# A hybrid decoder layer on 8 cores: last sums in two quarters, turned inputs by two blocks, one weight unit split a head earlier

**Profiler page.** How to read it: one execution, slowest core, us unless ns; L and a number is a source line. 1 busy time by engine, 2 the same in 40 slices (tenths; PEclk the granted TensorE clock), 3 DMA queues, 4 the chain that set the end, 5 groups by cost and what they waited for, 6 DMA issues and landing times.

```text
span 935.4 us, 16159 instructions; the slowest of 8 cores (923.7 to 935.4 us)
## 1 busy us (share of the span) xinstructions
PE 871.4 (93%) x5072; PEld 737.6 (79%) x5072; DVE 624.9 (67%) x976; ACT 507.8 (54%) x910; POOL 62.4 (7%) x68
## 2 busy tenths in 40 slices
PE   5999999999999999999779999999899899979996
PEld 4887888888888888888668788987677698758884
DVE  5466564766748667575654656776796775678887
ACT  5255355554555445455443327546777756656774
POOL 0020020200202002020020000001220000000000
PEclk9999799999999999999979999999999999979998
DMA  8500000101001000011020235555867999289993
GB/s 252 168 25 23 24 23 23 47 14 34 24 23 47 23 23 24 23 46 47 23 68 24 87 95 163 184 172 163 294 219 233 320 334 309 91 275 304 339 319 134
DMA packets 34113, 118.47 MB, mean 127 GB/s; under 512 B 4208, under 2 KB 5616, under 8 KB 34032
## 3 DMA queue, kind: packets, MB, share of 16 engines
q1 hardware_dynamic: 33024, 113.78, 37.4%
q0 software_dynamic: 1008, 3.67, 1.4%
HBM read 116.91 MB, written 0.52 MB: 126 GB/s over the span
## 4 chain that ended last, share of the span: by engine, by line
PE 80%; ACT 5%; issue 5%; DMA 5%; DVE 4%; POOL 0%; ACTq 0%; DVEq 0%; SPq 0%; POOLq 0%
PE PP L229 7%; PE PP L231 7%; PE PP L230 7%; PE PP L250 5%; PE PP L252 5%; PE PP L251 5%; PE DA L857 3%; DMA raw<-in_weights 3%; PE DB L857 2%; PE ai_p L230 2%; PE DC L870 2%; PE ai_p L231 2%; PE ai_p L229 2%; PE DA L543 2%; PE DA L800 2%
## 5 line engine op out<-in xcount | busy, mean ns | idle before, releaser
L224 DVE TENSOR_TENSOR wlo<-raw,whi 128x1024 fp32r<-128x1024 f32 x115 | 142.6, 1260 | 62.6 <-ACT whi L219 60.3
L219 ACT ACTIVATE whi<-raw 128x1024 fp32r<-128x1024 f32 x115 | 118.8, 1054 | 17.8 <-DMA raw<-in_weights 12.7
L229 PE MATMUL PP<-xh,whi 128*128 128x512 f32 (+2 forms) x320 | 126.9, 397 | 1.4 <-ACTq L1205 1.4
L231 PE MATMUL PP<-xh,wlo 128*128 128x512 f32 (+2 forms) x320 | 116.8, 365 | 0.0
L230 PE MATMUL PP<-xl,whi 128*128 128x512 f32 (+2 forms) x320 | 116.3, 363 | 0.0
L250 PE MATMUL PP<-whi,xh 128*128 128x512 f32 x166 | 69.9, 421 | 11.8 <-DVE wlo L224 9.6
L231 PEld LDWEIGHTS PP<-xh,wlo 128*128 128x128 f32 x320 | 61.0, 191 | 9.9
L229 PEld LDWEIGHTS PP<-xh,whi 128*128 128x128 f32 x320 | 61.4, 192 | 8.1 <-issue 1.5
L252 PE MATMUL PP<-whi,xl 128*128 128x512 f32 x166 | 66.7, 402 | 0.0
L251 PE MATMUL PP<-wlo,xh 128*128 128x512 f32 x166 | 66.6, 402 | 0.0
L230 PEld LDWEIGHTS PP<-xl,whi 128*128 128x128 f32 x320 | 61.5, 192 | 6.1
(11 more groups left out here) (414 smaller groups left out, 2078.7 us busy)
## 6 DMA issues: line engine op xcount, KB each, us to landing
raw<-in_weights SPq DMA_DIRECT2D x153, 512.0 KB, 4.9
pr<-in_weights SPq DMA_DIRECT2D x20, 512.0 KB, 9.1
oa<-in_weights SPq DMA_DIRECT2D x10, 512.0 KB, 8.3
qT<-in_weights SPq DMA_DIRECT2D x10, 512.0 KB, 8.7
ga<-in_weights SPq DMA_DIRECT2D x10, 512.0 KB, 7.0
xn<-in_x_frame SPq DMA_DIRECT2D x8, 512.0 KB, 11.5
turned_p<-in_ln_g POOLq DMA_DIRECT2D x3, 512.0 KB, 5.4
turned_p<-in_ln_b POOLq DMA_DIRECT2D x3, 512.0 KB, 7.4
```

The lines of the kernel that those rows point to most:

```text
L219: act.activation(split_part(k, u, 0), tiles(k.raw[raw_slot(u)]), ACT.Copy).then_inc(k.w_rounded, 1)
L224: dve.tensor_tensor(split_part(k, u, 1), tiles(k.raw[raw_slot(u)]), split_part(k, u, 0).bitcast(F32), ALU.subtract).then_inc(k.w_split, 1)
L229: pe.matmul(out, w_hi, x_hi, start=first, stop=False)
L231: return pe.matmul(out, w_lo, x_hi, start=False, stop=last)
```

**Starting point.**

- time, median of 3 runs: 939.68 us (938.92 to 942.1)
- profiled execution: its time, its span: 936.43 us, 935.4 us
- spans of the 8 cores: 923.7 to 935.4 us
- busy: PE, PEld, DVE, ACT, POOL: 93%, 79%, 67%, 54%, 7%
- chain of waits, by engine: PE 80%, ACT 5%, issue 5%, DMA 5%, DVE 4%

**Reference program.**

```
h = sigmoid(gate_a) * (o_a @ w_br_a) + sigmoid(gate_b) * (o_b @ w_br_b)   # o_a: gated DeltaNet, 8 heads; o_b: dilated attention
x = layer_norm(alpha * x + h @ w_mix_out, ln1_g, ln1_b)
o = memory_attention(x, mem)                                             # 4 heads, 256 memory tokens
x = layer_norm(alpha * x + o @ w_xo, ln2_g, ln2_b)
a, b = split(x @ w_ffn13)                                                # D_FF = 2816
x = layer_norm(alpha * x + (silu(a) * b) @ w_ffn2, ln3_g, ln3_b)
```

**Change tried.** In the delta-net stage the second weight unit of the attention values (`V_UNITS + 1`) is rounded and its remainder taken in the step before the last head's, and `CUTS` moves two pieces of every head's query product from ahead of the fifth round's transposes to behind them. In the last stage the inputs `h`, `o` and `x2` are turned and split by two blocks (four turns each, still through two banks) instead of four. The last unit of the products `xo1` and of the last feed-forward half goes to two other banks of 256 columns each; what the earlier units summed is added to x before that unit ends, and each quarter after it. Statistics are taken of quarters of 256 columns. The remainder that stood between the second norm and the split of its output is taken later.

```diff
-        CUTS = (0, 4, 6, 12, 18, 24, 25, 26, 27, 28, 29, 30, 31, 32, 35, 36, 37, 38, PIECES)
+        CUTS = (0, 4, 6, 12, 18, 24, 25, 26, 27, 28, 29, 30, 31, 32, 33, 36, 37, 38, PIECES)
...
             copy_proj(act, h, K, 0)
-            split_round(act, unit(h, 1))
             if h == HEADS:
                 round_unit(k, act, V_UNITS + 2)
+            else:
+                split_round(act, unit(h, 1))
...
                     split_round(act, unit(h + 1, 0))
+                    if h == HEADS - 1:
+                        round_unit(k, act, V_UNITS + 1)
...
-            split_rest(dve, unit(h, 1))
             if h == HEADS:
                 rest_unit(k, dve, V_UNITS + 2)
+            else:
+                split_rest(dve, unit(h, 1))
...
             split_rest(dve, unit(h + 1, 0))
+            if h == HEADS - 1:
+                rest_unit(k, dve, V_UNITS + 1)
...
+QUARTERED = ("h", "o", "x2")
...
+def natural_quarters(k, pe, u, outs, xh, xl, m0, stationary, first_done):
+    hi, lo = split_part(k, u, 0), split_part(k, u, 1)
+    for q in range(2):
+        out = tiles(outs[q])
+        for i in range(2):
+            c = slice(4 * i + 2 * q, 4 * i + 2 * q + 2)
+            h, l = stationary(xh, m0 + i), stationary(xl, m0 + i)
+            pe.matmul(out, h, hi[:, c, :], start=i == 0, stop=False)
+            pe.matmul(out, h, lo[:, c, :], start=False, stop=False)
+            done = pe.matmul(out, l, hi[:, c, :], start=False, stop=i == 1)
+        if q == 0:
+            done.then_inc(first_done, 1)
     return done
...
+        QUARTERS = (OO[:, 0:HALF // 2], SC[:, 2 * HALF:2 * HALF + HALF // 2])
...
-                    turn(f"{name}{i}", [src[:, i * HALF + b * P:i * HALF + (b + 1) * P] for b in range(4)])
+                    n = 2 if name in QUARTERED else 4
+                    for b in range(0, 4, n):
+                        turn(f"{name}{(4 * i + b) // n}",
+                             [src[:, i * HALF + c * P:i * HALF + (c + 1) * P] for c in range(b, b + n)])
...
-                dve.bn_stats(bst[:, i, 6 * h:6 * h + 6], v).then_inc(s.sums_done, 1)
+                statistics(i, 2 * h)
+                statistics(i, 2 * h + 1)
+
+            def add_up_last(i, u, src, free):
+
+                dve.wait_ge(k.w_used, u)
+                v = X[:, H1]
+                dve.scalar_tensor_tensor(out=v, in0=v, scalar=ALPHA, in1=src, op0=ALU.mult, op1=ALU.add).then_inc(s.summed, 1)
+                dve.wait_ge(s.summed, SUMS[i] + 2)
+                if free is not None:
+                    dve.sem_inc(free, 1)
+                for q in range(2):
+                    if q == 0:
+                        dve.wait_ge(s.quarter, 16 + i)
+                    else:
+                        dve.wait_ge(k.w_used, u + 1)
+                    v, _ = quarter(i, 2 + q)
+                    dve.tensor_tensor(v, v, QUARTERS[q], ALU.add).then_inc(s.summed, 1)
+                    dve.wait_ge(s.summed, SUMS[i] + q + 3)
+                    statistics(i, 2 + q)
...
-            for i in range(2):
-                product(f"xo{i}", (OWN_SLOTS - 1) - 3 * i)
-                add_up(1, i, pj(f"xo{i}")[:, :], pj_free(f"xo{i}"))
+            product("xo0")
+            add_up(1, 0, pj("xo0")[:, :], pj_free("xo0"))
+            rests(LAST_UNIT["xo1"] + OWN_SLOTS - 4)
+            add_up_last(1, LAST_UNIT["xo1"], pj("xo1")[:, :], pj_free("xo1"))
             norm(1)
-            rests(LAST_UNIT["xo1"] + OWN_SLOTS - 3)
             lower_halves("x2", th, tl)
...
-            for i in range(2):
-
-                dve.wait_ge(k.w_used, UNITS - 1 + i)
-                add_up(2, i, SC[:, i * 512:(i + 1) * 512], None)
+            dve.wait_ge(k.w_used, UNITS - 1)
+            add_up(2, 0, SC[:, 0:HALF], None)
+            add_up_last(2, UNITS - 1, SC[:, HALF:2 * HALF], None)
             norm(2)
```

More of the change, by code:

```diff
@@ L252, in natural_unit @@
         done = pe.matmul(out, l, hi[:, c, :], start=False, stop=last and i == 1)
+    return done
+def natural_quarters(k, pe, u, outs, xh, xl, m0, stationary, first_done):
[10 more added lines that the diff above has]
+            done.then_inc(first_done, 1)
     return done
@@ L1522 @@
 TR_ORDER = ([f"p{hh}{i}" for hh in range(HG - 1) for i in range(3)] + ["oa0", "oa1"] + [f"p{HG - 1}{i}" for i in range(3)]
-            + ["ob0", "h0", "h1", "x10", "x11", "q0", "q1", "xp0", "xp1", "o0", "o1", "x20", "x21"]
+            + ["ob0"] + [f"h{i}" for i in range(4)] + ["x10", "x11", "q0", "q1", "xp0", "xp1"]
+            + [f"{n}{i}" for n in ("o", "x2") for i in range(4)]
             + [f"g{j}" for j in range(FF_PARTS)])
+QUARTERED = ("h", "o", "x2")
 SPLIT_ORDER = [n for n in TR_ORDER if not n.startswith(("p", "q", "xp"))]
@@ L1545, in own_places @@
         mask = sb("mask", [P, ALL_KEYS])
-        bst, mv = sb("bst", [P, 3, 12]), sb("mv", [P, 3, 2])
+        bst, mv = sb("bst", [P, 3, 24]), sb("mv", [P, 3, 2])
         rs, unused = sb("rs", [P, 3]), sb("unused", [P, 1])
@@ L1608, in own_places @@
         s.sums_done = sem("op_sums_done")
+        s.quarter = k.landed[4]
         s.stats_done = sem("op_stats_done")
@@ L1629, in own_places @@
                   pr[0][:, 0:UNIT], pr[1][:, 0:UNIT], ga[:, :]]
-        LAST_TURNS = ("oa1", f"p{HG - 1}2", f"p{HG - 2}2", f"p{HG - 1}2", "h1")
+        LAST_TURNS = ("oa1", f"p{HG - 1}2", f"p{HG - 2}2", f"p{HG - 1}2", "h3")
         U0, END = FIRST["z", 0], UNITS
@@ L1637, in own_places @@
         X1_TURN = 5
+        SUMS = (0, 2, 6)
+        QUARTERS = (OO[:, 0:HALF // 2], SC[:, 2 * HALF:2 * HALF + HALF // 2])
         def pj(name):
@@ L1724, in project @@
                         bank(name)
-                    if turned is not None and i % 2 == 0:
+                    if turned in QUARTERED:
+                        pe.wait_ge(s.lo_done, SPLIT_USE[f"{turned}{i}"] + 1)
+                    elif turned is not None and i % 2 == 0:
                         pe.wait_ge(s.lo_done, SPLIT_USE[f"{turned}{i // 2}"] + 1)
-                    natural_unit(k, pe, u0 + i, pj(name)[:, :], xh, xl, 2 * i, i == 0, i == depth // 2 - 1,
-                                 lambda x, m: x[:, m, :]).then_inc(k.w_used, 1)
+                    if name == "xo1" and i == depth // 2 - 1:
+                        natural_quarters(k, pe, u0 + i, QUARTERS, xh, xl, 2 * i, lambda x, m: x[:, m, :],
+                                         s.quarter).then_inc(k.w_used, 1)
+                        continue
+                    natural_unit(k, pe, u0 + i, pj(name)[:, :], xh, xl, 2 * i, i == 0,
+                                 i == depth // 2 - 1 - (name == "xo1"), lambda x, m: x[:, m, :]).then_inc(k.w_used, 1)
                     if middle is not None and i in middle:
@@ L1849, in _ @@
                         pe.wait_ge(k.w_split, u + 1)
+                        if u == UNITS - 1:
+                            natural_quarters(k, pe, u, QUARTERS, gTh[(j - 1) % 2], gTl[(j - 1) % 2], 0, lambda x, m: x[:, m, :],
+                                             s.quarter).then_inc(k.w_used, 1)
+                            continue
                         natural_unit(k, pe, u, SC[:, i * 512:(i + 1) * 512], gTh[(j - 1) % 2], gTl[(j - 1) % 2], 0,
-                                     j == 1, j == FF_PARTS, lambda x, m: x[:, m, :]).then_inc(k.w_used, 1)
+                                     j == 1, j == FF_PARTS - i, lambda x, m: x[:, m, :]).then_inc(k.w_used, 1)
                         if j == FF_PARTS - 1 and i == 0:
@@ L1875, in high_halves @@
             def high_halves(name, out):
-                for i in range(2):
-                    high(f"{name}{i}", out[:, 4 * i:4 * i + 4, :])
+                n = 2 if name in QUARTERED else 4
+                for i in range(KT // n):
+                    high(f"{name}{i}", out[:, n * i:n * i + n, :], n)
             def gate(name, out, func, **kw):
@@ L2028, in lower_halves @@
             def lower_halves(name, hi, lo):
-                for i in range(2):
-                    lower(f"{name}{i}", hi[:, 4 * i:4 * i + 4, :], lo[:, 4 * i:4 * i + 4, :])
+                n = 2 if name in QUARTERED else 4
+                for i in range(KT // n):
+                    lower(f"{name}{i}", hi[:, n * i:n * i + n, :], lo[:, n * i:n * i + n, :], n)
             def soften(hh):
@@ L2054, in scale_o, with quarter, statistics @@
                 dve.tensor_scalar(ob[:, hh * P:(hh + 1) * P], OO[:, 0:P], rl[:, hh:hh + 1], None, ALU.mult).then_inc(s.o_scaled, 1)
+            def quarter(i, q):
+                return X[:, q * HALF // 2:(q + 1) * HALF // 2], bst[:, i, 6 * q:6 * q + 6]
+            def statistics(i, q):
+                x, out = quarter(i, q)
+                dve.bn_stats(out, x).then_inc(s.sums_done, 1)
             def add_up(i, h, src, free):
@@ L2061, in add_up @@
                 dve.scalar_tensor_tensor(out=v, in0=v, scalar=ALPHA, in1=src, op0=ALU.mult, op1=ALU.add).then_inc(s.summed, 1)
-                dve.wait_ge(s.summed, 2 * i + h + 1)
```

(6 more changed lines are left out.)

**After the run.** Change in run time: -1.0%.

The changed kernel takes 930.34 us (median of 5 runs) against 939.68 us: ratio 0.990, 95% interval 0.9878 to 0.9922, which is 7.3 to 11.5 us less. The profiled execution has a span of 929.3 us where the one before had 935.4; that one was near the lowest times of its kernel, so the two traces differ by less than the medians.

The account below looks back on a forecast made before the run. TensorE, busy 93% of the span, was taken to bound the kernel. Terms of -6.0 (last head), -3.5 (query pieces) and +2.0 (last stage) summed to -7.5 us, giving 932.2 us, range 928.0 to 937.0.

Parts of the forecast that it names:

- The last head: Last delta-net head: unit's rounding and remainder a head earlier ends TensorE's 7.75 us wait; net 6.0 us less.
- The step to the masked rows: Last delta-net head: vector engine, with one remainder left, begins L1102 at about 470.7 us instead of 477.0, 6.3 us earlier.
- The 0.3 us charged to the head before: Step before the last head: one more rounding on ScalarE and one more remainder ahead of the convolution cost 0.3 us.
- The query pieces: Every other head: two weight pieces behind transposes L870 mostly remove TensorE's 0.71 us wait; 0.5 us over seven heads, 3.5 less.
- The last stage: Longer vector chains at the end and before the second norm, plus bank waits in turning: together 2.0 us more.
- The end, from the first sum of the last norm: Last sum: two vector passes of 512 and six of 256 instead of four of 512, 3.9 us against 2.8, 1.1 more.
- The stretch from the first sum of the second norm to its aggregate: Before the second norm: the same longer vector chain, partly paid for by a remainder moved behind it; 0.4 us more.
- The turns by two blocks: Turning in quarters through two banks makes TensorE wait for a bank to be read; 0.5 us more over three places.

**Why the prediction held, and which terms were off.**

Forecast were 7.5 us less; measured are 9.3 (interval 7.3 to 11.5). The main cause of the gain is where it was put: in the last delta-net head, TensorE takes its instructions in order, and products of a weight unit that was not yet split stood ahead of the row transposes on which everything else in that head waits. Moving that unit's split a head earlier took 7.5 us off the head (57.43 to 49.97 us from its row sums to its end). With the split left where it was and only those products asked for later, the head still gave back 6.3 us and the kernel 0.6% (interval 0.3 to 0.9%), so it was mainly the order on TensorE; one remainder less on the vector engine gave the other 1.1.

- **The last head, forecast 6.0 us less, measured 7.4.** The step to the masked rows was right in mechanism and near in size: 5.9 us of a forecast 6.3 (6.5 on the core from whose rows it was forecast). Two parts were off. The 0.3 us charged to the head before did not appear: with the earlier split alone the last head began as before, 399.3 us after the first. And the rest of the head also fell, from 44.5 to 43.0 us on average, which the prediction left out: it priced a wait of TensorE at its length alone. Behind the wait the granted clock of TensorE was lower: on core 6 it was 0.50 over the eight microseconds about the end of the wait and 0.92 in a later stretch, against 0.80 and 1.00 with the change.
- **The query pieces, forecast 3.5 us less, measured 4.5.** The prediction had two weight pieces delay the transposes in every head and a wait behind them that would go; both are so. Each of the later periods fell by 0.73 us (57.71 to 56.98), not 0.5, and the first by 0.2. On average over the six cores the last head begins 5.2 us earlier, but that holds a delay of 5 us that one core had before, in its first two heads, and that is not the change's.
- **The last stage, forecast 2.0 us more, measured 4.5 (2.8 to 6.2) when this part alone was put into the old kernel.** This was the term that was mis-sized most. The end, from the first sum of the last norm, grew by 1.63 us on every core, not 1.1: six passes of 256 columns and two of 512 stand one behind the other on the vector engine with small waits between dependent ones. The stretch from the first sum of the second norm to its aggregate grew by 0.86 us, not 0.4: the early sum, meant to run beside TensorE's last unit, was kept by a weight remainder until that unit was at its last product. About 0.35 us of each is a gap that was not forecast and whose cause stays open; with only the turns put back to four blocks it was gone, and the two grew by 1.29 and 0.5 us. The turns by two blocks were charged 0.5 us at three places. At the first, where the third turn waits for a bank that the vector engine frees only after the gates' sum, the first product came 0.85 us later on average; at the second 0.22 us later, at the third 0.35 us earlier. These terms make 3.2 us. The rest of the 4.5 lies in products behind the first turns and in the feed-forward stretch, which differ by as much between the cores of one kernel.

In the executions in which every core had 0.97 of the full clock or more, the parts add up: the earlier split alone took 7.4 us off, the query pieces alone 4.7, and the last stage alone added 4.5, together 7.6 less, inside the interval of the whole. Over all executions the first two took only 0.3% each off, with intervals that reach 1.00; their executions with cores at a lower clock took 938.8 us and more.

That the total came so near is partly luck: the two gains were 1.4 and 1.0 us larger than forecast and the loss 2.5 us larger, and these misses cancel.

**What to carry to other kernels.**

Filler work on an engine that runs in order must be ready when its turn comes: a filler whose operand is still to be made turns into a wait for all that stands behind it. Read what ends the longest single wait in a dependent stage, then ask both for the operand earlier and for the filler later; here the second, one tuple, gave most of it. Splitting a final reduction into smaller parts did not pay here, as the engine that reduces lagged behind the last product already: each further pass lengthened the end. And a wait in the middle of TensorE's work can cost more than its length, so price what stands behind it too.

**What the runs showed of the hardware.**

The wait of TensorE cost more than its length on six of the eight cores. In the kernel before it is 7.75 to 7.83 us on every core. From 8 to 16 us behind the start of the first masked rows the granted clock was then 1.00 on two cores, 0.79 on three and 0.57 on three, and from those rows to the end of the stage they took 42.9, 44.5 and 45.9 us. In the changed kernel, without the wait, the clock there was 1.00 on all eight cores and the rest took 42.9 to 43.3 us; with the earlier split alone it was 1.00 on seven, and 0.79 with 44.5 us on the eighth. After the 7.75 us the products of 512 columns started 0.43 us apart on core 5 (471.33, 471.76, 472.18) where 0.23 is usual, and on core 6, where the wait ends at 465.32, the granted clock over eight microseconds was 0.50, half of the full one. Windows of core 6 before, whose columns are busy time and count of each engine, granted clock, DMA share and GB/s:

```profile
463.00:471.00 8.00, 5.68 (x21) 5.13 (x21) 3.16 (x2) 1.11 (x3) 1.09 (x1) 0.50 0.42 131
478.00:500.00 22.00, 20.95 (x134) 18.69 (x135) 9.12 (x24) 7.44 (x20) 0.00 (x0) 0.92 0.08 25
```

and after, in the same head:

```profile
454.00:462.00 8.00, 5.56 (x26) 4.61 (x26) 5.72 (x11) 5.27 (x9) 2.89 (x2) 0.80 0.00 0
470.00:490.00 20.00, 19.91 (x135) 17.28 (x135) 8.62 (x25) 7.18 (x21) 0.00 (x0) 1.00 0.09 28
```

The Trainium skill, "TensorE: Matmul & The Clock Gate", section "What's actually happening", has the clock at 1.2 GHz when the engine has been idle and at 2.4 when it has been busy. The spacings of 0.43 and 0.23 us are near these two to one.

The remainder of one unit, ahead of the masked rows in the kernel after, took 2.03 us while GpSimd's L1198 ran beside it. On that core (6) such a pass took 1.21 to 1.23 us in all 184 cases with no GpSimd instruction beside it, and up to 3.43 us beside GpSimd's other passes over two tiles of 1024 columns. The Trainium skill, "SBUF — State Buffer", section "Who interferes with whom", says that a vector instruction with two SBUF inputs contends with a GpSimd instruction that reads SBUF; the rows agree.

A gap of about 0.35 us moves with the program. In the changed kernel it stands before a statistic at the end (0.46 us idle at 922.15); with turns by four blocks the same pass follows after 0.1 us, the end takes 7.87 us instead of 8.22 and the stretch to the second aggregate 5.52 instead of 5.89; with sums in halves a gap of 0.46 us stands before the very last pass. It repeats on the cores of one kernel. What it is was not tried.
